# RWKV slot of a two-block network: the b Gram product half copied by ScalarE, the first level mask moved to GpSimd, and the first dx written into its own pair's bank

## The chip, the cores and the metric

One NeuronCore of a Trainium2 chip runs the whole program. The metric is the device time of one execution in microseconds (us); the kernel before takes 1351.01 us (median of 3 runs, 1350.69 to 1351.03). Engine names are those of the profile: PE is TensorE (PEld its weight loads), DVE is VectorE, ACT is ScalarE, POOL is GpSimd, SP is SyncE.

## The reference

A network of two blocks on 256 tokens of 1024 features: a short convolution layer and an RWKV-7 layer, then a sparse attention and a forgetting attention, each with an MLP behind it. All is float32. The change touches only the recurrence of the RWKV layer (16 heads of 64):

```
def frame_step(state, inp):
    r_t, w_t, k_t, v_t, a_t, b_t = inp
    sa = einsum('bhvk,bhk->bhv', state, a_t)
    state = state * w_t[:, :, None, :] + sa[..., None] * b_t[:, :, None, :] + v_t[..., None] * k_t[:, :, None, :]
    y_t = einsum('bhvk,bhk->bhv', state, r_t)
    return state, y_t
```

The kernel doesn't step through 256 tokens. It takes 4 chunks of 64 tokens; inside a chunk the recurrence is a triangular system, whose matrix (identity minus the strictly triangular part of the Gram product of a and b) is inverted by doubling: six levels of block size 1, 2, 4, ... 32. Between chunks a state of 64x64 per head is carried.

## The kernel before, in words

The 16 heads are 8 pairs of heads (128 partitions each), and a **slot** works on two pairs, named by q = 0, 1. There are four slots (s = 0 to 3). Each engine has one list of steps for a slot, `WKV_STEPS`, and issues them in that order; semaphores join the lists.

The steps that prepare slot s are, in order: `gram` (pair 0, pair 1), `tok` (0, 1), and for each level j = 1 to 5 the steps `t1` (0, 1) and `dx` (0, 1). Between them stand the chain steps `rhs`, `u`, `sy` of the slot before (three for each of 4 chunks): after `gram` 0 stands `rhs` 0, after `gram` 1 stand `u` 0 and `sy` 0, after `t1` 1 of level one `rhs` 1, after `dx` 0 of level one `u` 1, after `t1` 0 of level two `sy` 1, and so on. Slot 0 has no chain beside it; PE does matrix rows of the value projection there instead, and DVE and ACT do parts of the mixer's inputs.

What the steps do:

- `gram` on PE: at q = 0 the turned v goes into the banks `un`, then the b Gram product of both pairs into banks `acc[0]`, `acc[1]` (semaphore `g_done`); at q = 1 the k Gram product of both pairs into `acc[2]`, `acc[3]` (`gk_done`). A bank holds for each chunk 64 columns for a and 64 for r.
- `gram` on DVE, for each pair (lines 2012 to 2018): L2014 masks level 0 from the bank into `inv_t`, L2015 masks level 1 from the bank into `n_m[0]`, L2016 adds the identity to `inv_t`, L2017 writes the whole masked Gram product (128x512) to `nb_t`, L2018 transposes `inv_t` into `inv_x` and raises `inv_ready`. A `link` makes DVE wait for its own instruction before the next one.
- `gram` on ACT: L1296 copies turned v to `v_tok`, one pair at each of the two steps; `tok_out` counts these and the two copies `bk_tok` (L1312) behind them.
- `tok` on PE turns b and k into the banks `un`, behind a wait for both copies of v. On DVE it is L2022: the k Gram product of a pair masked into `nk_t` (128x512, `lak_ready`). On ACT, at q = 1, it is `wkv_build(s + 1)`: two exponentials (L1155, L1156) for the next slot.
- `t1` on PE: 16 or 32 small matmuls of the level's mask `n_m` with `inv_x`; ACT copies the result out (L1309 at level one, L1306 later, there behind two copies `x_crossed`). At level one ACT also copies `bk_tok` (L1312).
- `dx` on PE: the product with that copy; DVE adds it to `inv_t` (L2030) and transposes again (L2033, `inv_ready`). At level one dx of pair q lies in the second half of bank `acc[2 + q]`, so PE waits there for `nk_t` of that pair. From level two on the halves of `acc[q]` and `acc[2 + q]` are used together.
- GpSimd makes the masks of levels 2 to 5 from `nb_t` (L832, line 832), two for each level, into two buffers that alternate. Behind level 2 (slot 0: level 4) it builds b and k of the next slot (`build_bk`), behind level 3 (slot 0: level 5) a and r (`build_ar`), and at a slot's end it makes products for the gate. In slots 2 and 3 DVE, ACT and PE also do the group norm of the slot two before.
- On ACT in slot 0, between the two `gram` steps, stand the inverse norms of the mixer's inputs (`inverse_norms(2)`, L1184 to L1189); on DVE, in slot 0, the mixer's inputs of the fourth group come in three parts behind `dx` 1 of level one and two steps later on (L1904, L1905, then L1907, L1909, then L1911).
- The chain copies on ACT are `wkv_rhs` (L1315) and `wkv_u` (L1323); `keep_y` on DVE (L2002, L2004) takes y from the bank.

Of the kernel before, what the change touches and what calls it, by code (L numbers as in the profile page):

```python
# [7 lines left out]
ALU = mybir.AluOpType  # L8
# [92 lines left out]
def build(nc, A, out):  # L101

    with ExitStack() as ctx:
# [641 lines left out]
        def _(pool):  # L745
# [79 lines left out]
            for s in range(SLOTS):  # L825
                for j in WKV_LEVELS[1:]:
                    for q in range(2):
                        if j == 2:
                            pool.wait_ge(inv_ready, 12 * s + q + 1)
                        else:  # L830
                            pool.wait_ge(t1_done, 10 * s + 2 * (j - 3) + q + 1)
                        G.tensor_tensor(n_m[(j - 1) % 2][:, q, :, :], nb_t[s % 2][:, q, :, 0:CHUNK],  # L832
                                        level_t[:, j, :].unsqueeze(1).to_broadcast([P, CHUNKS, CHUNK]), ALU.mult).then_inc(nm_ready, 1)
                    if j == (2 if s else 4) and s + 1 < SLOTS:
                        build_bk(s + 1)
                    if j == (3 if s else 5) and s + 1 < SLOTS:
                        build_ar(s + 1)
# [43 lines left out]
        def _(act):  # L881
# [409 lines left out]
            for slot in range(SLOTS + 1):  # L1291
                for n, (step, s, j, q) in enumerate(wkv_steps(slot)):
                    if step == "gram":
                        act.wait_ge(v_done, s + 1)
                        act.wait_ge(lo_made, 2 * (BESIDE_SLOT[0] + 1))
                        A_(v_tok[SLOT_SET[s]][:, q, :, :], half_bank(un[q], 1), ACT.Copy).then_inc(tok_out, 1)  # L1296
                    elif step == "tok":
                        if q == 1 and s + 1 < SLOTS:
                            wkv_build(s + 1)
# [7 lines left out]
                    elif step == "t1":  # L1307
                        act.wait_ge(t1_done, 10 * s + 2 * (j - 1) + q + 1)
                        A_(t1[:, q, :, :], half_bank(acc[q], 0), ACT.Copy).then_inc(t1_out, 1)  # L1309
                        if j == 1:  # L1310
                            act.wait_ge(tok_done, s + 1)
                            A_(bk_tok[SLOT_SET[s]][:, q, :, :, :].rearrange("p b c s -> p (b c s)"), flat(un[q]), ACT.Copy).then_inc(tok_out, 1)  # L1312
                    elif step == "rhs":
# [193 lines left out]
        def _(dve):  # L1507
# [499 lines left out]
            for slot in range(SLOTS + 1):  # L2007
                for n, (step, s, j, q) in enumerate(wkv_steps(slot)):
                    xt, xn = inv_t[SLOT_SET[s]][:, q, :, :], inv_x[:, q, :, :]
                    if step == "gram":  # L2010

                        dve.wait_ge(g_done, s + 1)
                        raw_n = acc[q][:, :, :].rearrange("p a s -> p (a s)").rearrange("p (c q) -> p c q", c=CHUNKS)
                        V.tensor_tensor(xt, raw_n[:, :, 0:CHUNK], bc4(level_t[:, 0, :], CHUNKS), ALU.mult)  # L2014
                        link(V.tensor_tensor(n_m[0][:, q, :, :], raw_n[:, :, 0:CHUNK], bc4(level_t[:, 1, :], CHUNKS), ALU.mult))  # L2015
                        V.tensor_tensor(xt, xt, bc4(eye, CHUNKS), ALU.add)  # L2016
                        link(V.tensor_tensor(nb_t[s % 2][:, q, :, :], raw_n, bc4(c_("masks"), CHUNKS), ALU.mult))  # L2017
                        V.transpose(in_line(xn), in_line(xt)).then_inc(inv_ready, 1)  # L2018
                    elif step == "tok":

                        dve.wait_ge(gk_done, s + 1)
                        V.tensor_tensor(nk_t[s % 2][:, q, :, :], bank4(acc[2 + q]), bc4(c_("masks"), CHUNKS), ALU.mult).then_inc(lak_ready, 1)  # L2022
# [1040 lines left out]
```

## Time and profile before

| what | value |
|---|---|
| median of 3 runs | 1351.01 us |
| the profiled execution | 1352.79 us, its span 1351.0 us |
| busy share of the span | PE 96%, DVE 70%, ACT 53%, POOL 10% |
| slots 0 to 3 begin (first v turn on PE) | 429.23, 457.26, 479.79, 504.64 us |
| granted PE clock, 429 to 530 us | 1.00 |

A row of the timeline gives the start in us from the span's start, the duration in us, engine, line, operation, what it writes and reads, the count of merged instructions, and in brackets the idle time of the engine before it and what ended it. All small matmuls of a slot are issued by a helper and have line 2667; they are told apart by the tiles they write and read.

### The profile page before, as it was taken

The page shows a single profiled execution, that of the slowest core. Times are in us where ns is not written, and L with a number is a line of the kernel's source. Part 1 is how long each engine was busy: PE and PEld are TensorE (multiplying, and loading weights), DVE is VectorE, ACT ScalarE, POOL GpSimd, SP SyncE. Part 2 cuts the span into 40 slices and gives each one's busy share as a digit, 9 for nine tenths or more (in the row PEclk, how much of TensorE's full clock was granted, in tenths as well). Part 3 has the DMA queues.
Part 4 walks back from the last instruction along what each step waited for, and adds up shares of the span by engine and source line. Part 5 has one row for each costly group of instructions (what it writes and reads, how often), then busy time and mean ns, then how long its engine had stood idle before and what let it go on. Part 6 is the DMA issues. An engine that isn't in the chain of part 4 may idle for free. (4 is left out here: it accounts for less than half of the span.)

```text
span 1351.0 us, 25012 instructions
## 1 busy us (share of the span) xinstructions
PE 1294.6 (96%) x10507; PEld 1118.8 (83%) x10507; DVE 949.3 (70%) x1433; ACT 715.7 (53%) x1275; POOL 128.5 (10%) x133
## 2 busy tenths in 40 slices
PE   4999999999999888999999999999999999999997
PEld 2998888997899777788888887888888998888886
DVE  1887788976768876675566888666657677756655
ACT  2544544434477676564444648654445566644443
POOL 0000000010200765100000042000000021000000
PEclk9999999999999999999999999999999999999999
DMA  9996899995342013256665632466565544565561
GB/s 360 372 363 238 299 357 378 352 342 165 109 149 75 3 35 97 80 179 205 195 187 172 187 101 93 151 204 191 187 197 160 169 144 126 172 188 192 183 198 50
DMA packets 177559, 256.90 MB, mean 190 GB/s; under 512 B 10472, under 2 KB 122536, under 8 KB 177448
## 3 DMA queue, kind: packets, MB, share of 16 engines
q1 hardware_dynamic: 177448, 255.31, 56.7%
q8 instruction: 83, 1.36, 0.4%
q14 instruction: 28, 0.23, 0.1%
HBM read 254.25 MB, written 1.05 MB: 189 GB/s over the span
## 5 line engine op out<-in xcount | busy, mean ns | idle before, releaser
L1529 DVE TENSOR_TENSOR w_lo<-stage,w_hi 128x1024 fp32r<-128x1024 f32 (+1 forms) x372 | 448.2, 1240 | 162.3 <-ACT w_hi L897 161.9
L897 ACT ACTIVATE w_hi<-stage 128x1024 fp32r<-128x1024 f32 (+1 forms) x378 | 380.0, 1049 | 211.7 <-PE acc L2336 191.9
L2334 PE MATMUL acc<-w_hi,z_hi 128*128 128x512 f32 x640 | 253.0, 395 | 1.6 <-DVE z_lo L1978 1.6
L2336 PE MATMUL acc<-w_hi,z_lo 128*128 128x512 f32 x640 | 249.7, 390 | 0.0
L2335 PE MATMUL acc<-w_lo,z_hi 128*128 128x512 f32 x640 | 249.6, 390 | 0.0
L2277 PE MATMUL un<-h_both,w_hi 128*128 128x256 f32 x736 | 214.6, 292 | 1.8 <-POOL w_lo L868 1.1
L2278 PE MATMUL un<-h_both,w_hi 128*128 128x256 f32 x736 | 208.4, 283 | 0.0
L2279 PE MATMUL un<-h_both,w_lo 128*128 128x256 f32 x736 | 208.3, 283 | 0.0
L2277 PEld LDWEIGHTS un<-h_both,w_hi 128*128 128x128 f32 x736 | 141.0, 192 | 9.5 <-issue 5.4
L2334 PEld LDWEIGHTS acc<-w_hi,z_hi 128*128 128x128 f32 x640 | 120.2, 188 | 27.7 <-issue 3.9
L2278 PEld LDWEIGHTS un<-h_both,w_hi 128*128 128x128 f32 x736 | 141.2, 192 | 1.2 <-issue 0.7
L2336 PEld LDWEIGHTS acc<-w_hi,z_lo 128*128 128x128 f32 x640 | 120.2, 188 | 25.3
L2279 PEld LDWEIGHTS un<-h_both,w_lo 128*128 128x128 f32 x736 | 141.1, 192 | 0.0
L2335 PEld LDWEIGHTS acc<-w_lo,z_hi 128*128 128x128 f32 x640 | 120.3, 188 | 23.4
L2315 PE MATMUL un<-h_both,w_hi 128*128 128x512 f32 x384 | 121.2, 397 | 0.3 <-DVE w_lo L1529 0.3
L2315 PE MATMUL side<-h_both,w_hi 128*128 128x512 f32 x384 | 120.8, 396 | 0.4
L2318 PEld LDWEIGHTS side<-h_both,w_lo 128*128 128x128 f32 x384 | 72.3, 188 | 16.9
L2318 PEld LDWEIGHTS un<-h_both,w_lo 128*128 128x128 f32 x384 | 72.3, 188 | 16.8
L2318 PE MATMUL un<-h_both,w_lo 128*128 128x256 f32 x384 | 75.6, 278 | 0.0
L2318 PE MATMUL side<-h_both,w_lo 128*128 128x256 f32 x384 | 75.5, 278 | 0.0
L1811 DVE SCALAR_TENSOR_TENSOR ada_sum<-ada_buf,small,ada_sum 128x1024 f32<-128x1024 f32 x49 | 62.8, 1282 | 1.0
L2315 PEld LDWEIGHTS un<-h_both,w_hi 128*128 128x128 f32 x384 | 59.2, 189 | 1.6 <-DVE w_lo L1529 0.5
(397 smaller groups left out, 1902.6 us busy)
## 6 DMA issues: line engine op xcount, KB each, us to landing
stage<-in_mlp_w SPq DMA_DIRECT2D x64, 1024.0 KB
ada_buf<-in_ada_w SPq DMA_DIRECT2D x48, 1024.0 KB, 10.9
stage<-in_w_up SPq DMA_DIRECT2D x32, 1024.0 KB
stage<-in_w_down SPq DMA_DIRECT2D x32, 1024.0 KB
stage<-in_conv_w_in SPq DMA_DIRECT2D x12, 1024.0 KB
stage<-in_rw_w_rkv SPq DMA_DIRECT2D x12, 1024.0 KB
stage<-in_w_in_a SPq DMA_DIRECT2D x8, 1024.0 KB
stage<-in_w_kv_b SPq DMA_DIRECT2D x8, 1024.0 KB
```

What stands on the lines that cost most here:

```text
L897: A_(w_hi[u % 2][:, half, 0:n], stage[u % NSTAGE][:, half, 0:n], ACT.Copy).then_inc(hi_made, 1)
L1529: V.tensor_tensor(w_lo[u % 2][:, half, 0:n], stage[u % NSTAGE][:, half, 0:n], w_hi[u % 2][:, half, 0:n].bitcast(F32), ALU.subtract).then_i ...
L1811: V.scalar_tensor_tensor(out=to[:], in0=rows, scalar=by, in1=to[:], op0=ALU.mult, op1=ALU.add).then_inc(ada_weighed, 1)
L2277: MM(out, hi_l, hi_r, start=start, stop=False, skip_group_check=True)
L2278: MM(out, hi_l, lo_r, start=False, stop=False, skip_group_check=True)
L2279: return MM(out, lo_l, hi_r, start=False, stop=stop, skip_group_check=True)
L2315: MM(pair[:, m, :, :], wh[:, kt, c], h_both[:, kt, :, :], start=(kt == 0), stop=False, skip_group_check=True)
L2318: ins = MM(pair[:, m, 0, :], wl[:, kt, c], h_hi[:, kt, :], start=False, stop=(kt == KT - 1), skip_group_check=True)
L2334: MM(y, z_hi[:, kt, q], wh[:, i, :], start=(first and kt == 0), stop=False, skip_group_check=True)
L2335: MM(y, z_hi[:, kt, q], wl[:, i, :], start=False, stop=False, skip_group_check=True)
L2336: ins = MM(y, z_lo[:, kt, q], wh[:, i, :], start=False, stop=(last and kt == KT - 1), skip_group_check=True)
```

## The change

For each slot:

- DVE makes no level 1 mask any more, and masks only the r half of the b Gram product (128x256). The a half goes unmasked into `nb_t` by two ScalarE copies, one at each `gram` step: bank `acc[1]` first, behind `g_done`, then `acc[0]`, behind DVE's level 0 mask of pair 0 (`lak_ready`). DVE waits for the second copy (`tok_out`) before it masks the r half of pair 0. Both copies of v now stand at the first `gram` step.
- GpSimd makes the masks of levels 1 to 5 (10 instead of 8 for each slot). Levels 1 and 2 wait for the second ScalarE copy; PE's `t1` of level one now waits for its mask. `build_bk` and `build_ar` stand one level later in slots 1 and 2.
- dx of level one goes into `acc[q]`, so PE no longer waits for `nk_t` there. DVE makes `nk_t` of a pair behind that pair's `dx` step of level one; PE's `t1` of level two waits for it.
- `wkv_build(s + 1)` on ACT moves from `tok` 1 to behind the copy `bk_tok` of `t1` 1 at level one, ahead of the `wkv_rhs` copy of chunk 1.

```diff
@@ GpSimd
-                for j in WKV_LEVELS[1:]:
+                for j in WKV_LEVELS:
                     for q in range(2):
-                        if j == 2:
-                            pool.wait_ge(inv_ready, 12 * s + q + 1)
+                        if j <= 2:
+                            pool.wait_ge(tok_out, 4 * s + 2)
...
-                    if j == (2 if s else 4) and s + 1 < SLOTS:
+                    if j == (3 if s else 4) and s + 1 < SLOTS:
                         build_bk(s + 1)
-                    if j == (3 if s else 5) and s + 1 < SLOTS:
+                    if j == (4 if s else 5) and s + 1 < SLOTS:
                         build_ar(s + 1)
@@ ScalarE
-                        act.wait_ge(v_done, s + 1)
-                        act.wait_ge(lo_made, 2 * (BESIDE_SLOT[0] + 1))
-                        A_(v_tok[SLOT_SET[s]][:, q, :, :], half_bank(un[q], 1), ACT.Copy).then_inc(tok_out, 1)
-                    elif step == "tok":
-                        if q == 1 and s + 1 < SLOTS:
-                            wkv_build(s + 1)
+                        if q == 0:
+                            act.wait_ge(v_done, s + 1)
+                            act.wait_ge(lo_made, 2 * (BESIDE_SLOT[0] + 1))
+                            for m in range(2):
+                                A_(v_tok[SLOT_SET[s]][:, m, :, :], half_bank(un[m], 1), ACT.Copy)
+                            act.wait_ge(g_done, s + 1)
+                        else:
+                            act.wait_ge(lak_ready, 3 * s + 1)
+                        A_(nb_t[s % 2][:, 1 - q, :, 0:CHUNK], bank4(acc[1 - q])[:, :, 0:CHUNK], ACT.Copy).then_inc(tok_out, 1)
...
+                            if q == 1 and s + 1 < SLOTS:
+                                wkv_build(s + 1)
@@ VectorE
+                        if q:
+                            dve.wait_ge(tok_out, 4 * s + 1)
-                        V.tensor_tensor(xt, raw_n[:, :, 0:CHUNK], bc4(level_t[:, 0, :], CHUNKS), ALU.mult)
-                        link(V.tensor_tensor(n_m[0][:, q, :, :], raw_n[:, :, 0:CHUNK], bc4(level_t[:, 1, :], CHUNKS), ALU.mult))
+                        ins = V.tensor_tensor(xt, raw_n[:, :, 0:CHUNK], bc4(level_t[:, 0, :], CHUNKS), ALU.mult)
+                        if q == 0:
+                            ins.then_inc(lak_ready, 1)
+                            dve.wait_ge(lak_ready, 3 * s + 1)
+                        else:
+                            link(ins)
                         V.tensor_tensor(xt, xt, bc4(eye, CHUNKS), ALU.add)
-                        link(V.tensor_tensor(nb_t[s % 2][:, q, :, :], raw_n, bc4(c_("masks"), CHUNKS), ALU.mult))
+                        dve.wait_ge(tok_out, 4 * s + 2)
+                        link(V.tensor_tensor(nb_t[s % 2][:, q, :, CHUNK:2 * CHUNK], raw_n[:, :, CHUNK:2 * CHUNK], bc4(c_("masks")[:, CHUNK:2 * CHUNK], CHUNKS), ALU.mult))
...
-                            x_, dx = late(in_line(xt), j), late(flat(acc[2 + q])[:, 2 * P:4 * P], j)
+                            x_, dx = late(in_line(xt), j), late(flat(acc[q])[:, 2 * P:4 * P], j)
...
+                        if j == 1:
+                            dve.wait_ge(gk_done, s + 1)
+                            V.tensor_tensor(nk_t[s % 2][:, q, :, :], bank4(acc[2 + q]), bc4(c_("masks"), CHUNKS), ALU.mult).then_inc(lak_ready, 1)
@@ TensorE
-                        if j > 1:
-                            pe.wait_ge(nm_ready, 8 * s + 2 * (j - 2) + q + 1)
+                        if j == 2:
+                            pe.wait_ge(lak_ready, 3 * s + q + 2)
+                        pe.wait_ge(nm_ready, 10 * s + 2 * (j - 1) + q + 1)
...
-                        if j == 1:
-                            pe.wait_ge(lak_ready, 2 * s + q + 1)
```

## Rows read from the trace of the kernel before

**Rows 1.** The page: busy us, share of the span, instructions of TensorE.

```profile
PE 1294.6 (96%) x10507; PEld 1118.8 (83%) x10507; DVE 949.3 (70%) x1433; ACT 715.7 (53%) x1275; POOL 128.5 (10%) x133
```

**Rows 2.** Groups by form, 429 to 530 us: count, busy us, mean ns, idle before.

```profile
L2022 DVE TENSOR_TENSOR nk_t<-acc,const 128x512 f32<-128x512 f32 x8 | 5.1, 677 | 0.0
...
L1312 ACT ACTIVATE bk_tok<-un 128x512 f32<-128x512 f32 x8 | 4.8, 599 | 0.0
...
L1296 ACT ACTIVATE v_tok<-un 128x256 f32<-128x256 f32 x8 | 3.0, 377 | 1.6 <-PE un L2667 1.2 <-DVE w_lo L1529 0.4
```

**Rows 3.** Timeline of DVE, gram of pair 0, slot 2: start, us, instruction.

```profile
481.90 0.41 DVE L2015 TENSOR_TENSOR n_m<-acc,const 128x256 f32<-128x256 f32 x1
482.35 0.42 DVE L2016 TENSOR_TENSOR inv_t<-inv_t,const 128x256 f32<-128x256 f32 x1
482.69 0.68 DVE L2017 TENSOR_TENSOR nb_t<-acc,const 128x512 f32<-128x512 f32 x1
483.41 0.45 DVE L2018 STREAM_TRANSPOSE inv_x<-inv_t 128x256 f32<-128x256 f32 x1
483.78 0.39 DVE L2014 TENSOR_TENSOR inv_t<-acc,const 128x256 f32<-128x256 f32 x1
```

**Rows 4.** Timeline of slot 0: one row of ACT, three of DVE, one of PE.

```profile
432.45 1.08 ACT L1189 ACTIVATE ka_mix<-rw,small,vecT 128x256 f32<-128x256 f32 x2
...
439.56 0.69 DVE L1905 SCALAR_TENSOR_TENSOR tmp<-tmp 128x512 f32<-128x512 f32 x1
...
444.75 0.45 DVE L2033 STREAM_TRANSPOSE inv_x<-inv_t 128x256 f32<-128x256 f32 x1
...
445.22 0.69 PE L2667 MATMUL acc<-inv_x,n_m 64*64 64x64 f32 x32
...
445.80 1.26 DVE L1905 SCALAR_TENSOR_TENSOR tmp<-tmp 128x512 f32<-128x512 f32 x1
```

**Rows 5.** Timeline of slot 1: DVE, ACT and PE.

```profile
459.79 0.41 DVE L2014 TENSOR_TENSOR inv_t<-acc,const 128x256 f32<-128x256 f32 x1
...
461.02 0.62 ACT L1156 ACTIVATE w_inv<-rw 128x512 f32<-128x512 f32 x1
...
464.36 0.68 PE L2667 MATMUL acc<-inv_x,n_m 64*64 64x64 f32 x16 [1.50 <-DVE inv_x L2018]
...
465.85 0.29 ACT L1315 ACTIVATE wkv_rhs<-side 128x128 f32<-128x128 f32 x1
...
467.94 0.45 DVE L2033 STREAM_TRANSPOSE inv_x<-inv_t 128x256 f32<-128x256 f32 x1
...
468.51 0.27 PE L2667 MATMUL acc<-inv_x,n_m 64*64 64x64 f32 x2
```

**Rows 6.** Timeline of slot 2: PE, ACT and DVE.

```profile
485.60 0.40 PE L2667 MATMUL un<-const,b_fm 64*64 64x64 f32 x12 [1.62 <-issue]
...
488.46 0.31 ACT L1315 ACTIVATE wkv_rhs<-side 128x128 f32<-128x128 f32 x1
...
490.65 0.29 DVE L2030 TENSOR_TENSOR inv_t<-acc,inv_t 128x128 f32<-128x128 f32 x1 [0.73 <-PE acc L2667]
490.97 0.45 DVE L2033 STREAM_TRANSPOSE inv_x<-inv_t 128x256 f32<-128x256 f32 x1
...
491.52 0.27 PE L2667 MATMUL acc<-inv_x,n_m 64*64 64x64 f32 x2
```

**Rows 7.** Timeline of slot 3: GpSimd, PE and DVE.

```profile
510.08 0.91 POOL L832 TENSOR_TENSOR n_m<-nb_t,const 128x256 f32<-128x256 f32 x1
...
511.54 0.68 PE L2667 MATMUL acc<-inv_x,n_m 64*64 64x64 f32 x16 [0.49 <-DVE inv_x L2018]
...
515.29 0.29 DVE L2030 TENSOR_TENSOR inv_t<-acc,inv_t 128x128 f32<-128x128 f32 x1 [0.53 <-PE acc L2667]
515.62 0.45 DVE L2033 STREAM_TRANSPOSE inv_x<-inv_t 128x256 f32<-128x256 f32 x1
...
516.16 0.27 PE L2667 MATMUL acc<-inv_x,n_m 64*64 64x64 f32 x2
```

More of the change, by code:

```diff
@@ L2012, in _ @@
                         dve.wait_ge(g_done, s + 1)
+                        if q:
+                            dve.wait_ge(tok_out, 4 * s + 1)
                         raw_n = acc[q][:, :, :].rearrange("p a s -> p (a s)").rearrange("p (c q) -> p c q", c=CHUNKS)
-                        V.tensor_tensor(xt, raw_n[:, :, 0:CHUNK], bc4(level_t[:, 0, :], CHUNKS), ALU.mult)
-                        link(V.tensor_tensor(n_m[0][:, q, :, :], raw_n[:, :, 0:CHUNK], bc4(level_t[:, 1, :], CHUNKS), ALU.mult))
+                        ins = V.tensor_tensor(xt, raw_n[:, :, 0:CHUNK], bc4(level_t[:, 0, :], CHUNKS), ALU.mult)
[4 more added lines that the diff above has]
+                            link(ins)
                         V.tensor_tensor(xt, xt, bc4(eye, CHUNKS), ALU.add)
-                        link(V.tensor_tensor(nb_t[s % 2][:, q, :, :], raw_n, bc4(c_("masks"), CHUNKS), ALU.mult))
+                        dve.wait_ge(tok_out, 4 * s + 2)
+                        link(V.tensor_tensor(nb_t[s % 2][:, q, :, CHUNK:2 * CHUNK], raw_n[:, :, CHUNK:2 * CHUNK], bc4(c_("masks")[:, CHUNK:2 * CHUNK], CHUNKS), ALU.mult))
                         V.transpose(in_line(xn), in_line(xt)).then_inc(inv_ready, 1)
-                    elif step == "tok":
-                        dve.wait_ge(gk_done, s + 1)
-                        V.tensor_tensor(nk_t[s % 2][:, q, :, :], bank4(acc[2 + q]), bc4(c_("masks"), CHUNKS), ALU.mult).then_inc(lak_ready, 1)
                     elif step == "dx":
@@ L2736, in _ @@
                             for c in range(CHUNKS):
-                                ins = by_head(late(half_bank(acc[2 + q], 1)[:, c, :], j), t1[:, q, c, :], late(xt[:, c, :], j))
+                                ins = by_head(late(half_bank(acc[q], 1)[:, c, :], j), t1[:, q, c, :], late(xt[:, c, :], j))
                         ins.then_inc(dx_done, 1)
@@ L2747, in _ @@
                                 pe.wait_ge(tok_out, 4 * s + 4)
-                                pe.wait_ge(lak_ready, 2 * s + 2)
+                                pe.wait_ge(lak_ready, 3 * s + 3)
                                 pe.wait_ge(un_free, freed(V_RKV + 11))
```

## The prediction

> **What bounds the kernel now.** I read the page first, then the windows by stage, then the timelines of the four slots, engine by engine. The page shows TensorE busy for 96% of the span [rows 1]; outside the slots it is simply full. Inside a slot the reader is to see something else: the work goes round a ring, small matmuls on TensorE, a copy on ScalarE, matmuls again, an addition and a transpose on VectorE, and back, ten times (five levels, two pairs). Each engine waits for the one before it, and all issue in program order, so a microsecond lost in the ring moves everything behind it and, TensorE being full afterwards, the end. A microsecond saved counts only if no second wait stands just behind the first.
>
> Only level one differs after the change, so I ask one question of each slot: when can `t1` of level two, second pair, start? From there the lists are as before. It starts at about 445.5 in slot 0 (the second 16 of the 32 matmuls that begin at 445.22), at 468.51, 491.52 and 516.16 in slots 1 to 3 [rows 4 to 7]. In slots 1 to 3 that is 0.57, 0.55 and 0.54 us after the start of VectorE's transpose of that pair, L2033, at 467.94, 490.97 and 515.62 [rows 5 to 7].
>
> **What VectorE saves in gram.** By the starts of a pair's rows, the level 1 mask takes 0.45 with its link (481.90 to 482.35), the identity 0.34, the full mask into `nb_t` 0.72, the transpose 0.37 [rows 3]; the level 0 mask is the same form as the level 1 mask without a link, 0.34 by the row behind it (an estimate). A pair costs 0.34 + 0.45 + 0.34 + 0.72 + 0.37 = 2.22. Afterwards it is level 0 mask with link 0.45, identity 0.34, half mask with link 0.45 (the form of L2015), transpose 0.37: 1.61. Two pairs save 1.2 us a slot. Against it stands one wait: pair 0's half mask waits for ScalarE's copy of bank `acc[0]`, which begins when the level 0 mask ends and takes 0.38 by the equal shape of L1296 [rows 2]; with the semaphores at both ends about 0.9 after the start of gram, where the identity would be over at 0.8. I take 0.1 to 0.2.
>
> **What is put on the path.** `nk_t` stood where VectorE had nothing else to do: dx of level one was still to come. Now it stands behind that dx, and `t1` of level two waits for it. One takes 0.68 [rows 2], and it begins when the transpose is over in the queue, 0.37 after its start. So `t1` of the second pair starts at 0.37 + 0.68 = 1.05 after the start of L2033, against 0.55: **+0.5 us in each slot**, unless L2033 itself comes earlier. The mask of the first pair is hidden wherever VectorE idles ahead of the next addition: 0.73 in slot 2 and 0.53 in slot 3 [rows 6, 7].
>
> **Slot 0.** ScalarE's inverse norms stand between its two copies of the Gram product and run to 433.53 [rows 4], so VectorE's pair 0 waits there for some 2.5 us. TensorE is at rows of the value projection until level one, with VectorE ahead of it; I cost this at nothing (its cover gone: up to 0.4, since `nk_t` leaves that stretch and gives 1.3 back). At level one VectorE has no gap: the first `nk_t` pushes L2033 of pair 1 from 444.75 to 445.40, the second holds `t1` until 445.40 + 1.05 = 446.45: +0.95. The mixer's inputs behind it (L1905) move by two masks, 1.3, and the next dx addition stands behind them. L1905 took 1.26 beside GpSimd's masks, and 0.69 alone [rows 4]. If it meets them again the ring loses up to 1.3; if it escapes, 0.95 - 0.57 = 0.4. I take **+0.9**.
>
> A rule of the Trainium skill bears on this term. The page "SBUF — State Buffer", section "Who interferes with whom", says that a VectorE instruction with two SBUF inputs contends with a GpSimd instruction that reads SBUF, and that the second to issue is blocked until the first is through. The change puts two more GpSimd instructions into each slot; by the rule L1905 can't escape and slot 0 would lose 1.3, the sum below 2.65. By the two rows of L1905 it loses 0.57 of such time, which agrees in size but does not say when.
>
> **Slot 1.** Here VectorE's gram does hold TensorE: the second pair's `t1` of level one, at 464.36, waited 1.50 us for its transpose [rows 5]. Gram begins at 459.79; afterwards the second pair's transpose begins at 459.79 + 0.45 + 0.46 (identity and the wait) + 0.45 + 0.37 + 0.45 + 0.34 + 0.45 = 462.76 and takes 0.45: `t1` at 463.25, 1.1 earlier. But `wkv_build`, that cost nothing ahead of this wait (its second half at 461.02), now stands on ScalarE behind this `t1`: `t1` is over at 463.93, its copy holds the queue 0.3 and the `bk_tok` copy 0.5, the two exponentials 0.53 each (each about 0.1 less than its duration, as queued copies overlap): `wkv_rhs` at 465.8, against 465.85. The chain's u and, behind it in TensorE's list, dx of pair 1 come no sooner. VectorE gains 0.5 another way, by taking y in the gap ahead of that addition, so L2033 starts at about 467.4 and `t1` at 468.5, against 468.51. **0.0**, between -0.3 and +0.3.
>
> **Slot 2.** TensorE stood still for 1.62 us, until 485.60, in the turns of b, waiting for nothing that the profile names [rows 6]. By then VectorE's gram was almost over, so what VectorE saves is lost. `wkv_build` delays `wkv_rhs` from 488.46 to about 489.5; TensorE is at the group norm's bonus matmuls till then, which leaves about 0.15. So L2033 at 491.12 and `t1` at 492.17: **+0.65**, between 0.3 and 0.9.
>
> **Slot 3.** No `wkv_build`, but GpSimd is at gate products until 510.08 [rows 7]. The mask of level 1 is now the first thing it does then: at 0.91 each, one mask at 511.0 and the second at 511.7 to 511.9, where `t1` of pair 1 started at 511.54. +0.2, and +0.5 for `nk_t`: **+0.7**, between 0.4 and 1.0.
>
> **The sum.** 0.9 + 0.0 + 0.65 + 0.7 = 2.25 us. The profiled execution took 1352.79 around a span of 1351.0; it would be 1355.04. The median of the runs is 1351.01, which lies 1.78 below that execution, and I add the same: **1353.3 us**, +0.17%. By the bounds of the four slots, 0.4 - 0.3 + 0.3 + 0.4 = 0.8 to 1.3 + 0.3 + 0.9 + 1.0 = 3.5: 1351.8 to 1354.5, the forecast's own range. What a measurement of this kernel can tell from no change is about 0.2%, 2.7 us.
>
> **Rivals.** *VectorE decides, and gets faster.* If in slots 1 to 3 the ring starts as soon as VectorE's gram is over, and `nk_t` and `wkv_build` hide in the gaps that the earlier start opens, each of these gives what slot 1's `t1` shows, 1.1, less 0.2 for copies: -2.7 in three slots, 1348.3. For it: the 1.50 in slot 1, and 0.49 in slot 3 at the same place [rows 5, 7]. Against it: the stall in slot 2, GpSimd in slot 3, and the 0.5 of the second `nk_t`, behind which no gap lies. It decides if `wkv_rhs` comes over 0.5 before its old place. Chance 0.10.
>
> *The stall in slot 2 goes.* If the 1.62 depend on where TensorE's instructions lie, other waits may remove it; level one could then start by VectorE's time. That gives back 1.6 of the 2.25: 1351.7. The row's releaser is "issue", so nothing speaks against it but that the list is nearly the same length. Chance 0.12.
>
> *The masks are hidden.* The forecast's steps hold but something that I don't see (a wait in the group norm's steps) was late anyway in each slot: 1351.0. Little speaks for it: `t1` follows L2033 by the same 0.55 in three slots. Chance 0.13.
>
> *GpSimd becomes the bound.* Eight masks a slot became ten, 1.8 us more at 0.91, and `build_bk` and `build_ar` stand between later levels. If the masks of levels 3 to 5 come late in slots 1 to 3 by half a mask each, about 0.6 more for each slot: 2.25 + 1.8 = 4.05, 1355.1. It decides when TensorE's `t1` of a later level waits for `n_m`; in the trace of before, none of these waits is GpSimd's. Chance 0.15.
>
> **How the numbers follow.** Forecast 0.50. Its own spread puts about two fifths of it above 1353.7, so slower: 0.5 x 0.4 + 0.15 = 0.35. Faster: 0.10, less what of that rival falls short of 0.2%, 0.08. Within 0.2%: 0.57. Range for 8 in 10: the forecast's own 1351.8 to 1354.5, with the two rivals below it down to 1350.5 and the one above it to 1355.2.
>
> **What would show it.** Right, step by step: L2017 at half its width and near 0.4 us; no level 1 mask on VectorE; `nk_t` starting 0.37 behind L2033; `t1` of level two, pair 1, waiting for `nk_t` in all slots; in slot 1 `wkv_rhs` within 0.3 us of its old place, behind two exponentials; in slot 2 the stall of about 1.6; in slot 3 `t1` of level one waiting for GpSimd. The lengths of slots 0 to 2, 28.0, 22.5 and 24.85 by the starts of their first v turns, would become 28.9, 22.5 and 25.5. Wrong: slots 1 to 3 shorter by over 0.5 each, a stall that moves or goes, or `t1` of level two waiting for the transpose as before.

## The result, and the profile after

The changed kernel takes 1358.38 us (median of 5 runs, 1355.07 to 1360.34), the kernel before 1351.03 us beside it; the ratio is 1.0040, with a 95% interval of 1.0021 to 1.0059. It is slower, by more than the range of the prediction allowed (1355.2 at its upper end). The profiled execution took 1358.73 us.

The clock of each execution is part of what follows, so it comes first. The view by core of the changed kernel (span, mean granted clock of TensorE):

```profile
core 0: 1356.9 us, clock 0.992
```

In the profiled execution of before it was 0.997. TensorE runs at full clock or at half of it (2.4 or 1.2 GHz). The clock record of the trace after has half clock in the slots twice, for 3.4 us from 503.7 and for 10.2 us from 527.6, once behind them (3.4 us from 821.1) and at the very end; that of before has it nowhere in the slots, but for 3.4 us from 339.4 and at the end. Windows of 4 us of the changed kernel (window, its length, busy us of PE, PEld, DVE, ACT, POOL with counts, granted clock, DMA share, GB/s):

```profile
500.00:504.00 4.00, 2.53 (x92) 2.12 (x88) 2.90 (x9) 3.62 (x14) 0.86 (x1) 0.96 0.01 2
504.00:508.00 4.00, 3.87 (x132) 3.74 (x132) 2.26 (x8) 2.03 (x7) 2.20 (x2) 0.61 0.01 4
524.00:528.00 4.00, 2.53 (x90) 2.00 (x88) 2.52 (x8) 3.86 (x14) 0.00 (x0) 0.95 0.02 4
528.00:532.00 4.00, 3.44 (x81) 3.06 (x79) 2.83 (x9) 1.68 (x6) 1.20 (x1) 0.50 0.31 65
```

And three windows of the kernel before, then one of e3, an experiment below:

```profile
484.00:488.00 4.00, 2.40 (x107) 2.40 (x107) 3.52 (x9) 1.35 (x5) 2.54 (x3) 1.00 0.02 6
500.00:504.00 4.00, 2.89 (x112) 2.53 (x112) 3.20 (x10) 3.59 (x15) 0.00 (x0) 1.00 0.03 6
524.00:528.00 4.00, 2.97 (x112) 2.53 (x112) 3.18 (x11) 3.61 (x15) 0.00 (x0) 1.00 0.00 0
...
460.00:464.00 4.00, 1.90 (x88) 1.62 (x78) 3.87 (x10) 1.37 (x3) 1.03 (x2) 1.00 0.00 0
```

The reader is to see the column of the clock: 0.50 in a stretch where before had 1.00, each time behind a window in which TensorE worked 2.53 of 4 us. Such a window is not enough for a fall: before worked 2.40 of 4 us at 484 and e3 1.90 at 460, and both kept the full clock.

The two profiled executions also show where the time went. By the first v turn of slot 0 the changed kernel is 2.2 us ahead (427.00 against 429.23, the stretch at 339.4 being absent); its slots take 4.0 us more (104.3 against 100.3), 7.1 us of them at half clock; and what follows the slots, where the change has no part, takes 4.15 us more (825.62 against 821.47), with 9.9 us of half clock ahead of the final stretch. Together that is the 5.9 by which the spans differ.

The ring itself can be followed by its rows. Slot 0, timelines of VectorE and TensorE after, answering to [rows 4]:

```profile
432.29 0.42 DVE L2029 TENSOR_TENSOR nb_t<-acc,const 128x256 f32<-128x256 f32 x1 [2.70 <-ACT nb_t L1302]
...
443.17 0.45 DVE L2041 STREAM_TRANSPOSE inv_x<-inv_t 128x256 f32<-128x256 f32 x1
443.53 0.65 DVE L2045 TENSOR_TENSOR nk_t<-acc,const 128x512 f32<-128x512 f32 x1
444.11 0.80 DVE L1909 TENSOR_TENSOR tmp<-tmp,ss_inv 128x512 f32<-128x512 f32 x1
...
444.29 0.46 PE L2678 MATMUL acc<-inv_x,n_m 64*64 64x64 f32 x16 [0.76 <-DVE inv_x L2041]
...
444.95 1.18 DVE L1910 SCALAR_TENSOR_TENSOR tmp<-tmp 128x512 f32<-128x512 f32 x1
446.16 0.29 DVE L2038 TENSOR_TENSOR inv_t<-acc,inv_t 128x128 f32<-128x128 f32 x1
```

`nk_t` (now L2045) starts 0.36 behind the transpose (now L2041), and `t1` of level two waits for it by its semaphore (the profile names the releaser "issue" in slots 1 to 3, but `t1` starts 0.1 behind the end of `nk_t` in each, as at 468.14 below); VectorE has no gap up to the next addition. Slot 1, timelines of ScalarE, VectorE and TensorE after, answering to [rows 5]:

```profile
462.84 0.68 PE L2678 MATMUL acc<-inv_x,n_m 64*64 64x64 f32 x16 [0.58 <-DVE inv_x L2030]
...
464.85 0.63 ACT L1156 ACTIVATE w_inv<-rw 128x512 f32<-128x512 f32 x1
465.37 0.28 ACT L1320 ACTIVATE wkv_rhs<-side 128x128 f32<-128x128 f32 x1
...
465.70 0.45 PE L2678 MATMUL side<-wkv_rhs,inv_t 64*64 64x64 f32 x8 [1.04 <-ACT wkv_rhs L1320]
...
467.02 0.45 DVE L2041 STREAM_TRANSPOSE inv_x<-inv_t 128x256 f32<-128x256 f32 x1
467.39 0.65 DVE L2045 TENSOR_TENSOR nk_t<-acc,const 128x512 f32<-128x512 f32 x1
...
468.14 0.46 PE L2678 MATMUL acc<-inv_x,n_m 64*64 64x64 f32 x16 [0.28 <-issue]
```

The wait of 1.50 for the transpose of gram became 0.58, and 1.04 of waiting for `wkv_rhs`, behind the two exponentials, took its place. Gram itself begins later there, 3.06 behind the slot's first v turn where it was 2.53. VectorE's split of weights `w_lo` and a step of GpSimd (L802) ahead of it, before and then after:

```profile
458.62 1.25 DVE L1529 TENSOR_TENSOR w_lo<-stage,w_hi 128x1024 fp32r<-128x1024 f32 x1 [0.82 <-ACT w_hi L897]
458.74 2.02 POOL L802 TENSOR_TENSOR rw<-sq,vecT 128x512 f32<-128x512 f32 x1
...
457.32 1.04 POOL L802 TENSOR_TENSOR rw<-sq,vecT 128x512 f32<-128x512 f32 x1
457.67 1.77 DVE L1534 TENSOR_TENSOR w_lo<-stage,w_hi 128x1024 fp32r<-128x1024 f32 x1 [0.82 <-ACT w_hi L897]
```

In these rows the one of the two that starts second is the longer, by 0.5 (`w_lo`) or 1.0 (L802). After the change GpSimd's step starts first, 1.01 behind the first v turn (1.48 before).

Slots 2 and 3, timelines of TensorE and GpSimd after, answering to [rows 6, 7]:

```profile
485.25 0.40 PE L2678 MATMUL un<-const,b_fm 64*64 64x64 f32 x12 [1.70 <-issue]
...
492.02 0.46 PE L2678 MATMUL acc<-inv_x,n_m 64*64 64x64 f32 x16 [0.30 <-issue]
...
510.63 4.33 POOL L832 TENSOR_TENSOR n_m<-nb_t,const 128x256 f32<-128x256 f32 x6
...
511.68 1.36 PE L2678 MATMUL acc<-inv_x,n_m 64*64 64x64 f32 x32 [0.78 <-POOL n_m L832]
517.66 0.46 PE L2678 MATMUL acc<-inv_x,n_m 64*64 64x64 f32 x16 [0.29 <-issue]
```

The unnamed stall of slot 2 stayed (1.62 before, 1.70 now); in slot 3 `t1` of level one waits for GpSimd's mask.

Two tables serve all the experiments. The first is by slot, in one profiled execution of each kernel: from the first v turn to the next slot's, for slot 3 to the first chain step behind it, with the stretches of half clock that touch the slots. (Slot 3 of the kernel before begins at 504.68, not at 504.64, so its slot 2 is 24.89.)

| kernel | slot 0 | slot 1 | slot 2 | slot 3 | half clock (start, us) |
|---|---|---|---|---|---|
| before | 28.03 | 22.53 | 24.89 | 24.85 | none |
| after | 29.31 | 23.05 | 26.17 | 25.79 | 503.7 3.4; 527.6 10.2 |
| e1_nk_back | 28.83 | 22.59 | 25.94 | 24.78 | 502.9 6.8 |
| e2_wkv_back | 30.80 | 22.89 | 25.30 | 25.70 | 446.9 13.7; 528.8 6.8 |
| e3_own_bank | 29.15 | 24.11 | 25.34 | 25.49 | none |
| e4_warm | 30.10 | 22.95 | 25.77 | 25.85 | 453.7 6.8 |
| e6_gram_only | 28.82 | 21.69 | 25.57 | 25.02 | 501.0 3.4; 524.9 10.2 |
| e7_pair1_back | 28.64 | 22.59 | 25.84 | 24.87 | 502.8 6.8 |
| e8_gate_late | 30.11 | 22.93 | 26.02 | 24.79 | 453.0 6.8; 504.2 3.4; 528.1 6.8 |
| e9_together | 29.11 | 22.13 | 25.74 | 24.85 | 449.7 10.2; 500.9 6.8 |
| e10_gram_gate | 28.82 | 21.67 | 24.87 | 23.86 | none |
| e11_gram_copies | 27.92 | 21.68 | 24.85 | 25.20 | none |
| e12_before_gate | 28.03 | 22.54 | 27.32 | 25.41 | 485.3 3.4; 502.4 6.8 |

The second is by runs. Every run comes with its mean clock, and within a kernel the time follows it: the 18 runs of before in the first batch go from 1350.44 at 0.999 to 1355.92 at 0.991. One straight line with a constant for each kernel and a common slope, through all 196 runs, has a slope of 5.4 us for 0.01 of clock (plus or minus 0.5; kernels with six runs or more have 3.4 to 7.4 by themselves) and leaves 0.9 us unexplained in a run. The last column is the difference of the constants to the first batch of before, that is, at equal clock, with two standard errors; differences between two kernels below have theirs from the same fit.

| kernel | runs | median us | ratio, 95% interval | mean clock | at equal clock |
|---|---|---|---|---|---|
| before, three batches | 18, 35, 29 | 1351.87, 1352.01, 1352.16 | | 0.9961, 0.9953, 0.9960 | 0, +0.2, 0.0 |
| after | 5 | 1358.38 | 1.0040, 1.0021 to 1.0059 | 0.9922 | +3.9 ± 1.0 |
| e1_nk_back | 11 | 1353.39 | 1.0009, 1.0000 to 1.0019 | 0.9965 | +1.6 ± 0.7 |
| e2_wkv_back | 6 | 1355.87 | 1.0034, 1.0022 to 1.0047 | 0.9925 | +2.6 ± 0.9 |
| e3_own_bank | 7 | 1355.55 | 1.0033, 1.0022 to 1.0044 | 0.9951 | +3.8 ± 0.8 |
| e4_warm | 5 | 1357.62 | 1.0046, 1.0034 to 1.0059 | 0.9944 | +4.7 ± 0.9 |
| e6_gram_only | 12 | 1353.35 | 1.0002, 0.9989 to 1.0014 | 0.9952 | +0.9 ± 0.7 |
| e7_pair1_back | 11 | 1354.10 | 1.0010, 0.9998 to 1.0022 | 0.9946 | +1.7 ± 0.7 |
| e8_gate_late | 12 | 1355.37 | 1.0023, 1.0011 to 1.0035 | 0.9933 | +2.2 ± 0.7 |
| e9_together | 11 | 1350.75 | 0.9984, 0.9972 to 0.9995 | 0.9960 | -1.4 ± 0.7 |
| e10_gram_gate | 11 | 1351.23 | 0.9996, 0.9987 to 1.0005 | 0.9963 | -0.6 ± 0.7 |
| e11_gram_copies | 12 | 1351.20 | 1.0002, 0.9990 to 1.0015 | 0.9953 | -0.5 ± 0.7 |
| e12_before_gate | 11 | 1351.35 | 0.9997, 0.9986 to 1.0008 | 0.9966 | +0.2 ± 0.7 |

So of the difference of means, 6.0 us (1358.1 against 1352.2), 3.9 is there at equal clock, and 0.0039 of clock at 5.4 for 0.01 is the other 2.1 (both against the first batch of before; the slope makes this split good to about 1). The changed kernel ran in a batch of its own; the five runs of before beside it have no clock on record, but their mean, 1352.4, is that of the other batches. The clock of a kernel varies by about 0.003 from run to run, so a mean of five is good to 0.0027 and one of twelve to 0.0017.

### The profile page after: what moved, and what is told of

It reads as the page before. It is cut to its first block and busy times, and to the rows that moved or that the text cites. A ratio compares the mean times of both kernels' runs of the same rounds, so it can differ in the third digit from the quotient of the medians.

```text
span 1356.9 us, 25020 instructions
## 1 busy us (share of the span) xinstructions
PE 1298.6 (96%) x10507; PEld 1122.2 (83%) x10507; DVE 943.9 (70%) x1425; ACT 718.1 (53%) x1283; POOL 133.6 (10%) x141
## 3 DMA queue, kind: packets, MB, share of 16 engines
HBM read 254.25 MB, written 1.05 MB: 188 GB/s over the span
```

## The experiments

**e1_nk_back**: the changed kernel, `nk_t` back at the tok steps.

```diff
+                    elif step == "tok":
+                        dve.wait_ge(gk_done, s + 1)
+                        V.tensor_tensor(nk_t[s % 2][:, q, :, :], ...).then_inc(lak_ready, 1)
...
-                        if j == 1:
-                            dve.wait_ge(gk_done, s + 1)
-                            V.tensor_tensor(nk_t[s % 2][:, q, :, :], ...).then_inc(lak_ready, 1)
```

> One part of the change undone: VectorE makes nk_t at the two tok steps again, ahead of dx of level one; all else is the changed kernel. Ring theory (the loss is what stands late in the ring: the second nk_t holds level two by 0.5 us in each slot, and slot 0 by 1.0): t1 of level two, second pair, follows the transpose by about 0.55 again in all slots; slots 0 to 3 get shorter by about 1.0, 0.5, 0.5 and 0.5, so 2.5 us under the changed kernel at the same clock. Clock theory (the larger part of the loss is TensorE at 1.2 GHz for some 17 us of the changed profile, set off by the longer idle stretches of the ring): the stretch at 1.2 GHz in slots 3 and 4 gets shorter or goes too, and the time falls by 4 to 6 us, to the kernel before. Rival (the parts don't matter, the clock falls by chance): time as the changed kernel's, ratio to before 1.003 to 1.005.

It gives back 5.0 us by the medians and 2.3 at equal clock; the clock itself, 0.9965, is that of before again. Slots 1 and 3 are at their old lengths. Slot 0 is not (28.83), which e11 takes up, nor is slot 2 (25.94), where 3.2 us are at half clock.

**e2_wkv_back**: the changed kernel, `wkv_build` back at the second tok step.

```diff
+                    elif step == "tok":
+                        if q == 1 and s + 1 < SLOTS:
+                            wkv_build(s + 1)
...
-                            if q == 1 and s + 1 < SLOTS:
-                                wkv_build(s + 1)
```

> One part of the change undone: ScalarE makes the next slot's two exponentials at tok 1 again, ahead of the copies of level one; all else is the changed kernel. Ring theory: in slot 1 wkv_rhs of chunk 1 comes 1.0 us sooner and the slot loses up to 0.5; in slot 2 TensorE's wait of 0.21 for wkv_rhs goes; slots 0 and 3 as in the changed kernel: together 0.5 to 1.0 us under it at the same clock. Clock theory: little changes in the stretches at 1.2 GHz, since slots 2 and 3 hardly change; time within 1 us of the changed kernel. Rival (wkv_build is what costs): 2 us or more under it.

1.3 ± 1.1 less at equal clock, at the same low clock. Slot 1 gains only 0.16, and slot 2 0.87, of which a part is the clock's: with `wkv_rhs` early again (7.98 from the slot's start, 9.06 in the changed kernel) it is the two `nk_t` that hold slot 1: its second addition has no idle time ahead of it. The first 2.8 us of that slot are at half clock, and VectorE's gram waits 0.49 for TensorE behind them, so at full clock it may gain up to 0.65.

**e3_own_bank**: the kernel before, with only dx of level one in its own bank and `nk_t` behind it.

```diff
-                    elif step == "tok":
-                        dve.wait_ge(gk_done, s + 1)
-                        V.tensor_tensor(nk_t[s % 2][:, q, :, :], ...).then_inc(lak_ready, 1)
...
-   late(flat(acc[2 + q])[:, 2 * P:4 * P], j)
+   late(flat(acc[q])[:, 2 * P:4 * P], j)
...
+                        if j == 1:
+                            dve.wait_ge(gk_done, s + 1)
+                            V.tensor_tensor(nk_t[s % 2][:, q, :, :], ...).then_inc(lak_ready, 1)
...
+                        if j == 2:
+                            pe.wait_ge(lak_ready, 2 * s + q + 1)
...
-                        if j == 1:
-                            pe.wait_ge(lak_ready, 2 * s + q + 1)
```

> One part of the change alone, put into the kernel before: dx of level one in its own pair's bank, nk_t behind it; VectorE makes the level 1 mask and the whole nb_t as before, GpSimd eight masks. Ring theory: each slot loses what nk_t costs where it now stands, 0.5 in slots 1 to 3 and 1.0 in slot 0, less what dx gains by not waiting for nk_t (at most 0.4, the wait of VectorE ahead of it in slots 1 and 3): 1.5 to 2.5 us over the kernel before at the same clock. Clock theory: with the ring longer by 2 us there are stretches at 1.2 GHz in slots 2 to 4 as in the changed kernel, and the loss is 4 to 6 us. Rival (the copies on ScalarE and the masks on GpSimd are what costs): within 1 us of the kernel before.

This part alone costs 3.8 ± 0.8 at equal clock, as much as the whole change. Its profiled execution has the clock at 1.00 through all four slots, so the slots can be read directly: +1.12, +1.58, +0.45 and +0.64, 3.79 together. Slot 1, timelines of VectorE and TensorE of this kernel:

```profile
466.24 0.65 DVE L2033 TENSOR_TENSOR nk_t<-acc,const 128x512 f32<-128x512 f32 x1
466.82 0.21 DVE L2002 COPY tmp<-side 128x64 f32<-128x64 f32 x1
467.04 0.46 DVE L2004 COPY tmp<-side 64x64 f32<-64x64 f32 x2
467.52 0.29 DVE L2026 TENSOR_TENSOR inv_t<-acc,inv_t 128x128 f32<-128x128 f32 x1
467.85 0.45 DVE L2029 STREAM_TRANSPOSE inv_x<-inv_t 128x256 f32<-128x256 f32 x1
468.22 0.65 DVE L2033 TENSOR_TENSOR nk_t<-acc,const 128x512 f32<-128x512 f32 x1
...
468.97 0.43 PE L2666 MATMUL acc<-inv_x,n_m 64*64 64x64 f32 x13 [0.28 <-issue]
```

The first `nk_t` and the copies of y stand in the way of the second addition (no idle time in brackets ahead of 467.52), and the second `nk_t` in the way of `t1`. Both cost, not only the second. But 0.52 of slot 1's 1.58 lies ahead of all this: gram begins 3.05 behind the first v turn (2.53 before), because VectorE's `w_lo` took 1.77 there, as in the changed kernel (the rows of that stand with slot 1 above).

**e4_warm**: the changed kernel with 18 matmuls that nobody reads, three at each of six places where TensorE waits, each time behind a wait for the bank that they write. Nothing is left out.

```diff
+  if (step == "dx" and q == 0 and (s, j) in ((1, 3), (2, 3), (2, 4), (3, 3), (3, 4))) or (slot == SLOTS and n == 0):
...
+      for _ in range(3):
+          MM(un[1][:, 0, 0:128], ident, const[0][:, 0:128], start=True, stop=True)
```

> The changed kernel with three matmuls of 128x128x128 more, whose result nobody reads, put where TensorE waits about 1 us for ScalarE (ahead of dx of level 3 in slots 1 to 3 and of level 4 in slots 2 and 3, first pair) and ahead of the first chain step behind slot 3: 18 in all, about 0.75 us at each place. Clock theory: the ring is as long as in the changed kernel (slots within 0.3), TensorE stays at 2.4 GHz in slots 2 to 4, and the time falls by 3 to 5 us, to within 2 or 3 us of the kernel before. Ring theory: the slots stay as they are and so does the time, or it grows by up to 1 us where a matmul is in the way. Rival (the clock falls by the length of the stretch and not by what TensorE does in it): stretches at 1.2 GHz as in the changed kernel.

The five runs have clocks of 0.994 and 0.995 where the changed kernel had 0.991 to 0.994, and both stretches of half clock between 500 and 540 are gone from its profile (one at 453.7 is new). 0.0022 of clock are worth 1.2 us; at equal clock the kernel is 0.9 ± 1.2 slower, and the median moved by 0.8 only, where 3 to 5 were expected. That filling the waits raises the clock agrees with the runs but is not shown by them, since 0.0022 is within what two means of five differ by; that it pays they speak against.

**e6_gram_only**: e1 and e2 together. What is left of the change is the half copy by ScalarE, the level 1 masks on GpSimd, and dx in its own bank.

> The changed kernel with nk_t back at the tok steps and wkv_build back at the second tok step: what is left is the half copy of the Gram product by ScalarE, the level 1 masks on GpSimd and dx of level one in its own bank. Theory 1 (nk_t behind dx is the cost of the ring, wkv_build adds about 1 us, the Gram part is worth nothing): about 1.3 us below the kernel with nk_t alone put back (1353.4), so 1351.8 to 1352.6, same as before; TensorE still waits about 0.8 us in slot 0 for a w_lo split that stands behind nk_t. Rival (the Gram part itself costs, by GpSimd's late masks in slot 3 and by ScalarE's copies): still 1353 to 1354, wkv_build being free. Second rival (VectorE's saved gram time comes out at last): 1349.5 to 1350.5, slot 1 a microsecond shorter than before.

0.9 ± 0.7 over before at equal clock. Slot 1 is 0.84 shorter, the first place where VectorE's saving shows. Against it stands slot 0; its timeline of TensorE:

```profile
437.82 0.39 PE L2290 MATMUL side<-h_both,w_hi 128*128 128x256 f32 x1 [0.82 <-DVE w_lo L1535]
```

TensorE, full in this stretch before, waits for a split of weights that stands behind VectorE's 2.70 us wait and both `nk_t`.

**e7_pair1_back**: the changed kernel with only pair 1's `nk_t` back at tok.

```diff
+                    elif step == "tok" and q == 1:
...
-                        if j == 1:
+                        if j == 1 and q == 0:
...
-                            pe.wait_ge(lak_ready, 3 * s + q + 2)
+                            pe.wait_ge(lak_ready, 3 * s + 3)
```

> The changed kernel with the nk_t of pair 1 alone back at the second tok step; that of pair 0 stays behind its dx. Theory 1 (the second nk_t, between the transpose of pair 1 and t1 of level two, is what costs, 0.5 us a slot, and the first is hidden): about 2 us below the changed kernel (1358.4 there at its clock), so 1355.5 to 1356.5, the gap from the transpose's start to t1 back at 0.55 in slots 1 to 3. Rival (the first costs as much, since the second addition is pushed by it): 1 us or less below, 1357 to 1358, and the addition of pair 1 without an idle gap ahead of it.

2.2 ± 1.0 less at equal clock, all that e1 gave back: in the changed kernel the second `nk_t` has the price that theory 1 gave it (2.0), and the first is covered. The second addition has indeed no gap ahead of it in slot 1, as the rival said, but nothing is lost by that there, since `wkv_rhs` is late anyway.

**e8_gate_late**: the changed kernel with GpSimd's gate products of slot 2 behind the level 1 and 2 masks of slot 3.

```diff
+                    if j == 2 and s == 3:
+                        gate_products(2)
...
-                gate_products(s)
+                if s != 2:
+                    gate_products(s)
```

> The changed kernel with GpSimd's gate products of slot 2 moved behind the level 1 and 2 masks of slot 3. Theory 1 (GpSimd's late first mask costs slot 3 about 0.2 us, the rest of its 0.9 is nk_t): within 0.5 us of the changed kernel, and the wait of t1 for n_m in slot 3 (0.78) replaced by a wait for inv_x of about 0.5. Rival (the mask's 0.78 is on the path in full): 0.8 us below it, slot 3 0.7 to 0.8 us shorter.

Slot 3 falls from 25.79 to 24.79, and the time at equal clock by 1.7 ± 1.0: the rival is right, GpSimd's late mask was on the path in full. (It kept back what VectorE saves: `t1` of level one, pair 1, stood 6.87 behind the slot's first v turn before, 6.83 after and 6.07 here.) Slot 3, timeline of VectorE after:

```profile
509.59 0.39 DVE L2021 TENSOR_TENSOR inv_t<-acc,const 128x256 f32<-128x256 f32 x1
510.01 0.94 DVE L2027 TENSOR_TENSOR inv_t<-inv_t,const 128x256 f32<-128x256 f32 x1
510.87 0.41 DVE L2029 TENSOR_TENSOR nb_t<-acc,const 128x256 f32<-128x256 f32 x1
```

and the same steps of this kernel, with GpSimd's row:

```profile
509.31 2.97 POOL L832 TENSOR_TENSOR n_m<-nb_t,const 128x256 f32<-128x256 f32 x4 [1.71 <-ACT nb_t L1305]
...
510.09 0.39 DVE L2024 TENSOR_TENSOR inv_t<-acc,const 128x256 f32<-128x256 f32 x1
510.51 0.49 DVE L2030 TENSOR_TENSOR inv_t<-inv_t,const 128x256 f32<-128x256 f32 x1
```

GpSimd's late work cost twice: the masks came late, and VectorE's addition of the identity took 0.94 beside the last gate product, against 0.49 here. The rule of the Trainium skill that the prediction weighed ("SBUF — State Buffer", "Who interferes with whom") is seen in that row: the addition reads two SBUF operands and is long, its neighbours read a PSUM bank and are not.

**e10_gram_gate** and **e11_gram_copies** take the two faults of e6 away one at a time: the first has e8's edit, the second makes both ScalarE copies of slot 0 at its first gram step, ahead of the inverse norms.

```diff
-                        else:
-                            act.wait_ge(lak_ready, 3 * s + 1)
-                        A_(nb_t[s % 2][:, 1 - q, :, 0:CHUNK], ...).then_inc(tok_out, 1)
+                        for m in ((1, 0) if q == 0 else ()) if s == 0 else (1 - q,):
+                            if m == 0:
+                                act.wait_ge(lak_ready, 3 * s + 1)
+                            A_(nb_t[s % 2][:, m, :, 0:CHUNK], ...).then_inc(tok_out, 1)
```

> The Gram part alone (nk_t and wkv_build at the tok steps) with the gate products of slot 2 behind the level 2 masks of slot 3. Theory 1 (GpSimd's late mask costs slot 3 a microsecond only where nk_t stands behind dx too, since slot 3 had 25.0 here without it and 24.8 seems its floor): 0 to 0.4 us below the Gram part alone (1353.4 there), slot 3 near 24.85; slot 0 keeps TensorE's wait of 0.8 for w_lo. Rival (it gives 1 us whatever stands beside it): 1 us below.

> The Gram part alone with both ScalarE copies of slot 0 at its first gram step, ahead of the inverse norms. Theory 1 (VectorE's wait of 2.7 us for that copy came out as TensorE's wait of 0.8 for w_lo, all of it on the path): 0.8 to 1.2 us below the Gram part alone, the wait for w_lo gone, slot 0 at 28.0 where the clock stays up. Rival (the wait is taken up by another one in slot 0, the inverse norms being late by then): no difference over 0.3, and another wait of about 0.8 in slot 0.

Both profiled executions kept the full clock in the slots. With the gate products late slot 3 is 23.86, 0.99 below before: 24.8 was no floor, and theory 1 is wrong there; at equal clock the kernel gains 1.5 ± 0.8 on e6. With the copies early slot 0 is 27.92, the wait for `w_lo` gone, 1.3 ± 0.8 on e6 at equal clock, as theory 1 had it; by the medians 2.1 for each, noise of the clock included. In the second kernel, slot 3, timeline of TensorE, GpSimd still holds `t1`:

```profile
509.75 1.36 PE L2681 MATMUL acc<-inv_x,n_m 64*64 64x64 f32 x32 [1.01 <-POOL n_m L832]
```

**e9_together**: e6 with both edits.

> The changed kernel with nk_t and wkv_build back at tok, the gate products of slot 2 behind the level 2 masks of slot 3, and in slot 0 both ScalarE copies of the Gram product at the first gram step, ahead of the inverse norms. Theory 1: each of the costs found is taken away, and the gram time that VectorE saves shows in slots 1 and 3: 1 to 2 us below the kernel before, 1349.5 to 1351, slot 0 no longer than 28.1, slot 1 no longer than 22.3. Rival (the ring has no use for an earlier gram, the stall in slot 2 and ScalarE's chain copies hold it): 1351.5 to 1352.5, same as before.

1350.75 us, ratio 0.9984 (0.9972 to 0.9995): faster than both kernels, than the one before only by 0.16%. The slots that e10 and e11 show at full clock add up to what it should gain: 27.92 + 21.68 + 24.86 + 23.86 = 98.3 against 100.3 of before; at equal clock 1.4 ± 0.7 is measured. (Its own profile had 17.1 us of half clock in the slots.)

**e12_before_gate**: the kernel before with the gate products of slot 2 late.

> The kernel before with GpSimd's gate products of slot 2 behind the level 2 masks of slot 3, nothing else changed. Theory 1 (in the kernel before no t1 waits for GpSimd in slot 3, so its masks have time): same as before within 0.5 us, slot 3 24.8. Rival (GpSimd beside VectorE makes VectorE's gram longer in slot 3): 0.5 to 1 us faster, VectorE's gram in slot 3 shorter.

No difference (+0.2 ± 0.7 at equal clock): where VectorE makes the level 1 mask, GpSimd's order is free.

## Why the prediction was wrong

The sign of the change, the order of the steps and most waits came as forecast; the size did not. From 1351.01 + 2.25 to 1358.38 there are three differences, 1.9, 1.65 and 1.0; they add up to 4.5 of the 5.1 us that were missed, and the rest is within what five runs can tell.

1. **The step that failed: the ring's sum was added to the time as if the clock of the slots stayed what [rows 2 to 7] had, full.** No term and no rival had it fall. It is worth 1.9 (1.7 to 2.1 by the batch): mean clock 0.9922 in the changed kernel, 0.9953 to 0.9961 before. The sum of the ring alone, 3.9, would have given 1354.9 from the forecast's own start, inside the range; from the start of point 3 it would be 1355.9, just outside. What makes the clock fall stays open. The fall from 0.9957, the mean of all 82 runs of before, is just clear of the 0.0027 to which a mean of five is known, so a part of it may be chance. The changed kernel's two falls stand behind windows with less work on TensorE, and e4 with its waits filled had a higher clock; but windows with still less work passed without a fall, e9 fell at 449.7 behind one of 2.96 of 4 us, and e3 lengthens the slots as much as the whole change and has 0.9951, while e2 and e8 are low at 0.9925 and 0.9933. Which wait decides, or whether any does, no run here isolates.

2. **Terms of the ring that were too small**, 2.25 against 3.9 ± 1.0. By the start of `t1` of level two, pair 1, counted from the slot's first v turn, slots 0 to 3 lost 1.0, 0.58, 0.93 and 0.65, 3.2 together, against 0.9, 0.0, 0.65 and 0.7; slot 0 lost 0.3 more behind that point.
   - *Slot 0*: by the start of `t1` as forecast. But the level's next addition came 1.29 later (19.16 from the slot's start, 17.87 before), the two `nk_t` in full: the mixer's two inputs took 1.98 together after and 1.91 before (0.65 and 1.26), so none of the 0.4 by which the forecast stayed below 1.3 was won back. The bound of 1.3, which was also what the rule of the Trainium skill gave, was the value to take.
   - *Slot 1*: "0.0" rested on `wkv_rhs` standing still. It came 9.06 after the slot's start, 8.59 before: gram gave 0.57 of the expected 1.1 (`t1` of level one, pair 1, at 6.53 for 7.10; in e10 6.23), and the exponentials then took that and 0.47 more. What gram lost, it lost before it began: the forecast left its start at 459.79, 2.53 behind the first v turn, and behind the longer `w_lo` it came at 3.06. The y copies found no gap to move to. With `wkv_build` alone put back the slot is 22.89 (e2), for there the `nk_t` hold it.
   - *Slot 2*: the stall stayed, as forecast. The transpose of pair 1 came 0.36 later (11.54 from the slot's start, 11.18 before) where I had allowed 0.15 for `wkv_rhs`, and `t1` 1.12 behind it instead of 1.05.
   - *Slot 3*: the sum held: `t1` of level one, pair 1, came no later than before (6.83, 6.87 before; 0.2 had been allowed for GpSimd), and `nk_t` took 0.6. The masks' start, 510.63, was foreseen; the lengthened VectorE was not, nor that VectorE's saving was there to be had: e8 and e10 show GpSimd's order worth 1.0 by itself. The two terms add up: with either removed the slot is back at 24.8 (e1, e8), with both it is 23.86 (e10), 1.9 below the changed kernel.

3. **The number to start from.** 1351.01 was the median of three runs; 82 further runs have medians of 1351.87 to 1352.16, so the start was about 1.0 low. That profiled execution was 1.78 longer than its median, and its clock record accounts for most of that by the 3.4 us of half clock at 339.4. Slots began at 428.70 to 429.23 in the five profiles that have that stretch, and at 426.93 to 427.71 in the eight that don't.

What was right: L2017's half stayed near 0.42, `nk_t` at 0.37 behind the transpose and `t1` of level two behind `nk_t`, the absorbed wait of gram in slot 0 (the cover was named there, `nk_t` leaving the stretch; e1 and e6 put it back and the loss appears, 0.82 for the forecast's "up to 0.4"), the wait for GpSimd in slot 3. The rivals: VectorE's faster gram does decide, but only once `nk_t`, `wkv_build`, the copy of slot 0 and the gate products are put right (e9); the stall of slot 2 did not go, though its condition was met in part (it hangs on a place in TensorE's list, as the last section shows); "GpSimd becomes the bound" had a size near the ring's 3.9 by another mechanism, since no mask of levels 3 to 5 is waited for.

## What to carry to other kernels

Where engines hand work round a ring, the time that one engine saves counts only after the instructions moved on to the ring's last link have been counted in full; here 1.3 us of masks in each slot, put between a transpose and its reader, cost 3.8 us in all (0.5 of it by way of `w_lo`) where the saving, with GpSimd's and ScalarE's order put right, was worth up to 2.0 by the slots, while the same saving without them made the kernel faster. A step moved to an idle engine has to be checked against what that engine does just then: one reorder on GpSimd was worth 1 us in a slot, and nothing before the change. Compare runs with their clocks beside them, and give the clock a place in the forecast: here it moved the runs of one program as far as the change did.

## What the runs showed of the hardware

- A microsecond at half clock has no single price. Where TensorE is full it cost half of itself: 3.4 us at 339 moved the slots by 1.65 (428.87 against 427.22, the means of the two groups of profiles above). In a slot, where TensorE waits for others, slot 0 of e9 with 6.4 us of it was 1.2 longer than the same slot of e11 without, about 0.2 for each us; the first 2.7 us of slot 1 cost e8 nothing (22.93, the same code without in the changed kernel 23.05); and 3.4 us in slot 2 of e12 put `t1` of level two 6.02 behind that of level one, 4.80 before. Over all runs the price is 0.2 as well: 0.01 of clock is 27 us at half clock and costs 5.4. The Trainium skill, in "TensorE: Matmul & The Clock Gate", section "HAM oscillation — how this bites in real kernels", counts half of the throttled time; the first case agrees, those in the slots do not.
- The same program lost more or less clock from run to run: the 18 runs of before in one batch had mean clocks from 0.991 to 0.999, 5.5 us apart, which is as much as the change that was to be measured. The stretch at 339, in code that all kernels share, is in five of the 13 profiles.
- The unnamed stall of slot 2 belongs to a place in TensorE's instruction list. In all 13 profiles it stands behind the same number of recorded instructions of TensorE (weight loads, matmuls and waits), 8897, and lasts 1.18 to 1.88 us. In the kernel before and in most others that is behind 18 of the 32 turns of b; in e3, with four waits fewer up to there, behind 20; in e4, with six records of matmuls and six of weight loads more, behind 12. So no other engine's work sets where it begins; what TensorE waits for there, no run shows. The rows of e3, then e4:

```profile
485.99 0.39 PE L2666 MATMUL un<-const,b_fm 64*64 64x64 f32 x11 [1.57 <-issue]
...
486.53 0.51 PE L2678 MATMUL un<-const,b_fm 64*64 64x64 f32 x19 [1.18 <-issue]
```
